# A mixture-of-experts stage: from dense blocks in a dynamic loop to fixed experts, shared overflow blocks and a ring of six

## The chip, the core and the metric

One core of one Trainium2 chip runs one program: an encoder layer for 1024 tokens of width 1024, all of it in float32. The metric is the device time of one execution in microseconds, as the median of several runs.

## The reference

The layer has attention and a state-space branch, a merge, a mixture of experts, a gated embedding and a last norm. The change touches the mixture of experts alone:

```python
scores = sigmoid(xf @ w_router)                    # 1024 tokens, 64 experts
# the best 4 of 8 groups of experts, then the best 8 experts of these
top_w = top_w / sum(top_w) * 2.5
for each expert e:                                  # w_gate, w_up: 1024 x 128; w_down: 128 x 1024
    hid = silu(xf @ w_gate[e]) * (xf @ w_up[e])
    routed += (hid * gate[:, e]) @ w_down[e]
out = routed + shared expert
```

Each token goes to 8 of 64 experts, so there are 8192 pairs of a token and an expert, 128 per expert in the mean. How many an expert gets is known only when the router has run.

## The kernel before

**The plan.** After the router, VectorE gives each pair a place: a block of 128 slots and a slot in it. An expert with n pairs gets ceil(n / 128) blocks, one after the other, and the experts' blocks are packed densely. The place (DEST, L1245) is the expert's first block times 128 plus the pair's position among the expert's pairs. A sum of one-hot products on TensorE (`fill_slots`, L1734, `blk_hot` with MAXB = 128 columns) turns the places into a table of tokens by slot and block. For each block the plan also writes the expert's number and its slot in the weight ring (`rows`), and for each expert the block at which it ends (`ends`).

**The blocks.** Each of five engines walks over the blocks in a loop whose count is read from `ends`:

- POOL: `gather` reads the token numbers of a block and fetches their rows into `xg` (two buffers); `store_y` writes the block's result to `y_rows` in HBM.
- TensorE: `turn_x` (L1789, eight transposes of x), `turn_h` (L1810, one transpose of hid), `gate_up` (L1801, eight matmuls of 128 x 128 by 256 columns) and `down` (L1820, two of 512 columns). A float32 matmul is two passes, each with a weight load of its own in the trace. The order in a step is turn_x(t+1), turn_h(t-1), gate_up(t), down(t-1). gate_up reads expert and ring slot from `rows` into registers, waits for `w_ready` to be past that expert, and addresses the weights by the register.
- VectorE and ScalarE: each copies half of the transposed x (`take_x`) and half of y (`take_y`); ScalarE makes silu, VectorE `hidden` (L1358) and `take_h` (L1365). y has two banks in PSUM, written and read in turn.
- SyncE: the weights. The ring has four slots of 1.5 MB. For each further expert SyncE waits until the last block of the expert that holds the slot is done (`y_made`), issues the load (L405), and waits for the load before it, to count up `w_ready`. One part of `w_ple_gate`, needed after the stage, is loaded with every fourth expert (L400).

The first four experts' weights are loaded early, beside the shared expert's work. When all blocks are done (`moe_done`), POOL gathers each token's eight results from `y_rows`, VectorE adds them with their gates, and the embedding and the last norm follow, tile by tile. Their buffers `h2t`, `pg`, `pT` and one of the pair buffers have their own place in SBUF; most of the pair buffers lie over the weight ring.

Of the kernel before, what the change touches and what calls it, by code (L numbers as in the profile page):

```python
# [18 lines left out]
I32 = mybir.dt.int32  # L19
# [29 lines left out]
MAXB = P  # L49
AHEAD = 3  # L50
SKIP = 4096
RING = 4
# [55 lines left out]
def build(nc, A, out):  # L108
# [29 lines left out]
    with ctx:  # L138
# [105 lines left out]
        ends = sb("ends", [P, E + 2], I32)  # L244
# [4 lines left out]
        wsg = sb("wsg", [P, NC, 2, SH])  # L249
        wsd = sb("wsd", [P, 2, D])  # L250
# [10 lines left out]
        cnt = sb("cnt", [P, 6, E])  # L261

# [11 lines left out]
        h2t = sb("h2t", [P, 4, D])  # L274
        pg = sb("pg", [P, 2, D])
        pT = sb("pT", [P, 2, T])
        yhigh = sb("yhigh", [P, D])
# [5 lines left out]
        ylow = nc.alloc_sbuf_tensor_at("ylow", [P, 2 * TOPK - 4, D], F32, offset=at["wexp"])  # L283
        ypair = [ylow[:, n, :] for n in range(2 * TOPK - 4)] + [lp[:, n, :] for n in range(3)] + [yhigh[:]]
# [10 lines left out]
        def _(sp_):  # L295
# [75 lines left out]
            for e in range(RING):  # L371
                dma(wexp[:, e, :], A["w_exp"][e]).then_inc(S(f"ld_w{e}"), 16)
# [13 lines left out]
            for e in range(RING - 1):  # L386
                sp_.wait_ge(S(f"ld_w{e}"), 16)
                sp_.nop().then_inc(S("w_ready"), 1)
# [5 lines left out]
            for i in range(4):  # L394
                dma(h2t[:, i, :], h2_tiles[i]).then_inc(S(f"ld_e{i}"), 16)
            wpg_parts = wpg[:].rearrange("p c n -> p (c n)").rearrange("p (q n) -> p q n", q=E // RING)
            dma(wpg_parts[:, 0, :], A["w_ple_gate"][0]).then_inc(S("ld_last"), 16)
            with sp_.Fori(1, E // RING) as q:

                dma(wpg_parts[:, bass.ds(q, 1), :].rearrange("p a n -> p (a n)"),  # L400
                    A["w_ple_gate"][bass.ds(q, 1)].rearrange("q p n -> p (q n)")).then_inc(S("ld_last"), 16)
                for r in range(RING):
                    last = sp_.value_load(ends[0:1, bass.ds(RING * q + (r - RING), 1)], min_val=0, max_val=MAXB)
                    sp_.wait_ge(S("y_made"), last + 1)
                    dma(wexp[:, r, :], A["w_exp"][bass.ds(RING * q + r, 1)].rearrange("e p n -> p (e n)"))\  # L405
                        .then_inc(S(f"ld_w{r}"), 16)
                    k = (r - 1) % RING
                    sp_.wait_ge(S(f"ld_w{k}"), 16 * q + (16 if r >= 1 else 0))
                    sp_.nop().then_inc(S("w_ready"), 1)
            for e in range(E - 1, E):  # L410
                sp_.wait_ge(S(f"ld_w{e % RING}"), 16 * (E // RING))
                sp_.nop().then_inc(S("w_ready"), 1)


            out_tiles = out.rearrange("(i p) d -> i p d", p=P)
            for i in range(NT):
                if i + 4 < NT:
                    sp_.wait_ge(S("h3_done"), i + 1)
                    dma(h2t[:, i % 4, :], h2_tiles[i + 4]).then_inc(S(f"ld_e{i % 4}"), 16)
                sp_.wait_ge(S("out_done"), i + 1)  # L420
                dma(out_tiles[i], pg[:, i % 2, :]).then_inc(S(f"st_out{i % 2}"), 16)
# [5 lines left out]
        def _(pool_):  # L427
# [60 lines left out]
            gather(0, 0)  # L488
            gather(1, 1)
            pool_.wait_ge(S("ends_ready"), 1)  # L490
            rounds = pool_.value_load(ends[0:1, E + 1:E + 2], min_val=0, max_val=MAXB // 2 - 2)
            pool_.wait_ge(S("xt_ready"), 1)
            gather(2, 0)
            pool_.wait_ge(S("xt_ready"), 2)
            gather(3, 1)
            for k in range(2):
                pool_.wait_ge(S("xt_ready"), 3 + k)
                gather(4 + k, k)
                store_y(k, k)
            with pool_.Fori(1, pool_.snap(rounds + 1)) as m:  # L500
                for k in range(2):
                    t = 2 * m + (1 + k)
                    pool_.wait_ge(S("xt_ready"), t + 2)
                    gather(t + 3, k)
                    store_y(t - 1, k)
            last = pool_.snap(2 * rounds + 3)
            store_y(last - 1, 0)
            store_y(last, 1)
            pool_.wait_ge(S("gathered0"), 8 * last + 24)
            pool_.wait_ge(S("gathered1"), 8 * last + 24)  # L510
            pool_.wait_ge(S("stored0"), 16 * rounds + 32)
            pool_.wait_ge(S("stored1"), 16 * rounds + 32)
# [6 lines left out]
        def _(act):  # L519
# [27 lines left out]
            act.dma_start(y_rows.rearrange("(b p) d -> p b d", p=P)[:, E:MAXB, :], bcast(const[:, 0:D], 1, MAXB - E))\  # L547
# [130 lines left out]
            act.wait_ge(S("ends_ready"), 1)  # L678
            rounds = act.value_load(ends[0:1, E + 1:E + 2], min_val=0, max_val=MAXB // 2 - 2)

# [12 lines left out]
            def take_y(t, b, turn=None):  # L693
                act.wait_ge(S("y_made"), t + 2)
                if turn is not None:
                    act.wait_ge(S(f"stored{b}"), 16 * turn)
                f(yb[:, b, 0:HALF], psum[:, 5, :], ACT.Copy).then_inc(S("ya"), 1)
# [6 lines left out]
            silu(0, 0, True)  # L704
            for k in range(2):
                t = 1 + k
                take_x(t + 1, k % 2, False)
                silu(t, (1 + k) % 2, t < 2)
                take_y(t - 1, k)
            with act.Fori(1, act.snap(rounds + 1)) as m:  # L710
                for k in range(2):
                    t = 2 * m + (1 + k)
                    take_x(t + 1, k)
                    silu(t, (1 + k) % 2)
                    take_y(t - 1, k, m)
            last = act.snap(2 * rounds + 3)
            silu(last, 1)
            take_y(last - 1, 0, rounds + 1)
            take_y(last, 1, rounds + 1)


            act.wait_ge(S("ld_last"), 16 * (E // RING + 4))
# [27 lines left out]
            def square_of(i):  # L750
# [3 lines left out]
                own.add(f(junk, h2t[:, i % 4, :], ACT.Square, accum_out=stat[:, 0, i:i + 1]))  # L754
# [24 lines left out]
        def _(dve):  # L779
# [377 lines left out]
            def r_(k):  # L1157
                return rt[:, k]
# [65 lines left out]
            for i in range(NT):  # L1224
                own.add(v.scalar_tensor_tensor(out=rt[:, RANK, i, :], in0=rt[:, CUM, i, :], scalar=float(-TOPK * i),
                                               in1=rt[:, SEL, i, :], op0=ALU.add, op1=ALU.mult))

            dve.wait_ge(S("pos_ready"), 1)
            off = (SLOTS - 1) / (2 * SLOTS)
            tsc(cnt[:, 2, :], psum[:, 0, 0:E], 1.0 / SLOTS, ALU.mult, (SLOTS - 1) / SLOTS - off, ALU.add)  # L1230
            pos = psum[:, 3, :].rearrange("p (i e) -> p i e", i=NT)
            own.wait()
            tsc(cnt[:, 2, :], cnt[:, 2, :], ROUND, ALU.add)
            own.wait()


            tsc(cnt[:, 2, :], cnt[:, 2, :], ROUND, ALU.subtract, 1.0, ALU.max)
# [6 lines left out]

            own.add(v.scalar_tensor_tensor(out=r_(DEST), in0=bcast(cnt[:, 4, :], 1, NT), scalar=float(SLOTS),  # L1245
                                           in1=pos, op0=ALU.mult, op1=ALU.add))
# [31 lines left out]
            def block_rows():  # L1278
# [3 lines left out]
                own.add(v.tensor_reduce(blk[:, 0:1], cnt[:, 5, :], AX_X, ALU.add))  # L1282
                own.wait()
                tsc(blk[:, 0:1], blk[:, 0:1], float(E - 1), ALU.min)
                own.wait()
# [686 lines left out]
```

## Time and profile before

| | |
|---|---|
| median of 3 runs | 1863.03 us (1862.38 to 1865.44) |
| the profiled execution | 1876.49 us |
| its span | 1874.7 us |
| granted TensorE clock, mean | 0.942 of full speed |
| busy TensorE, VectorE, ScalarE, POOL | 1704.0, 805.3, 417.4, 298.1 us |
| read from and written to HBM | 233.75 and 99.61 MB |

The profile is of one execution. Its time is the span plus 1.8 us around it, and it is 13.5 us longer than the median of the runs. Matmuls are pipelined, and their ends are modelled: one that is shown as 0.27 us long may start 0.11 us after the one before. "Idle before" is an engine's idle time ahead of an instruction, with what ended it. "To landing" is the time from a DMA's issue to its last byte.

### The profile page before, as it was taken

The numbers are of one execution on the slowest core, as the hardware profiler recorded it, in microseconds if no ns is written. First come the engines' busy times: TensorE is split into PE (matmuls) and PEld (weight loads), VectorE is DVE, ScalarE is ACT, GpSimd is POOL, SyncE is SP. The second block draws the span as 40 slices with busy tenths as digits, with TensorE's granted clock in tenths as the row PEclk, the third lists the DMA queues.
The fourth block names the chain that finished last, engine by engine and source line by source line (L and its number), as shares of the span: only waits on it lengthen the run. The fifth ranks groups of instructions, "written<-read, shape, count | busy, mean of one in ns | idle before, by whom it ended". The sixth has DMA issues, their size and how long they took to land.

```text
span 1874.7 us, 22054 instructions
## 1 busy us (share of the span) xinstructions
PE 1704.0 (91%) x6645; PEld 1145.6 (61%) x6646; DVE 805.3 (43%) x1354; ACT 417.4 (22%) x748; POOL 298.1 (16%) x432
## 2 busy tenths in 40 slices
PE   6998969999999999899849899999998999992997
PEld 5765734444477777455525567777676777762665
DVE  6479485666531111111583222222222222226785
ACT  3111143333411110111100122222221222223434
POOL 0000010000000000000036122222222222225540
PEclk9999579999999999999879999999999999995999
DMA  5691000000111100232601898778888888857881
GB/s 222 267 399 74 0 0 1 1 5 27 56 51 51 42 33 29 112 112 79 269 1 43 324 338 289 282 271 273 327 284 292 308 275 278 304 195 255 287 288 46
DMA packets 75029, 318.41 MB, mean 170 GB/s; under 512 B 14113, under 2 KB 16481, under 8 KB 65377
## 3 DMA queue, kind: packets, MB, share of 16 engines
q1 hardware_dynamic: 30192, 167.74, 25.7%
q0 software_dynamic: 36576, 116.42, 16.7%
q10 hardware_dynamic: 8208, 33.55, 4.5%
q8 instruction: 33, 0.54, 0.1%
q14 instruction: 20, 0.16, 0.0%
HBM read 233.75 MB, written 99.61 MB: 178 GB/s over the span
## 4 chain that ended last, share of the span: by engine, by line
PE 70%; issue 14%; DVE 7%; DMA 6%; POOL 1%; ACT 1%; SPq 0%; POOLq 0%; DVEq 0%; ACTq 0%
PE psum L1801 17%; PE psum L1820 8%; PE psum L1705 6%; PE psum L1630 6%; PE psum L1668 4%; PE psum L1789 4%; PE psum L1682 3%; PE psum L1684 3%; PE psum L1683 3%; PE psum L1755 3%; PE psum L1616 2%; PE psum L1646 2%; DVE h2t L1423 2%; DMA xg<-hn_rows,idx 2%; PE psum L1647 2%
## 5 line engine op out<-in xcount | busy, mean ns | idle before, releaser
L1801 PE MATMUL psum<-wexp,xgT 128*128 x1504 | 357.2, 392 | 20.4 <-issue 7.6
L1801 PEld LDWEIGHTS psum<-wexp,xgT 128*128 128x128 f32 x1504 | 283.8, 194 | 75.3 <-issue 35.7
L523 ACT ACTIVATE lp<-psum 128x128 f32<-128x128 f32 (+1 forms) x188 | 82.2, 437 | 464.7 <-PE psum L1801 324.8
L1820 PE MATMUL psum<-wexp,lp 128*128 x376 | 176.8, 592 | 1.1 <-DVE lp L1365 1.1
L1358 DVE TENSOR_TENSOR lp<-lp,psum 128x128 f32<-128x128 f32 x94 | 27.1, 288 | 326.3 <-ACT lp L523 326.3
L1630 PE MATMUL psum<-pexp,vaug 128*128 128x512 f32 x256 | 131.9, 596 | 0.0
L1789 PEld LDWEIGHTS psum<-const,xg 128*128 128x128 f32 x752 | 88.3, 142 | 61.4 <-issue 61.2
L1705 PE MATMUL psum<-wout,mergedT 128*128 128x512 f32 x256 | 114.2, 606 | 5.3 <-DMA wout<-in_w_out 5.3
L473 POOL DMA_DIRECT2D y_rows<-lp x94 | 53.6, 570 | 380.0 <-DVE lp L1371 199.9
L1371 DVE COPY lp<-psum 128x512 f32<-128x512 f32 x94 | 65.0, 692 | 110.5 <-PE psum L1820 110.5
L465 POOL DMA_INDIRECT xg<-hn_rows,idx x96 | 98.7, 1028 | 83.2 <-POOL idx L461 83.2
L523 ACT ACTIVATE pexp<-psum 128x512 f32<-128x512 f32 x128 | 76.4, 597 | 157.1 <-PE psum L1647 157.1
L1789 PE MATMUL psum<-const,xg 128*128 128x128 f32 x752 | 98.6, 274 | 11.3 <-DMA xg<-hn_rows,idx 8.2
L784 DVE TENSOR_TENSOR sg<-sg,psum 128x512 f32<-128x512 f32 x32 | 20.6, 684 | 201.5 <-ACT sg L523 201.5
L1682 PE MATMUL psum<-xh,wh 128*128 128x512 f32 x256 | 105.9, 414 | 0.0
L1078 DVE TENSOR_REDUCE smax<-psum 128x1 f32<-128x1024 f32 x64 | 78.0, 1224 | 61.5 <-PE psum L1616 61.5
L1820 PEld LDWEIGHTS psum<-wexp,lp 128*128 128x128 f32 x376 | 71.4, 190 | 51.4 <-issue 46.6
L445 POOL MEMSET tab<- 128x3 f32 x1 | 0.1, 105 | 643.3 <-ACT xnT L523 643.3
L1684 PE MATMUL psum<-xl,wh 128*128 128x512 f32 x256 | 99.9, 390 | 0.0
L1683 PE MATMUL psum<-xh,wl 128*128 128x512 f32 x256 | 99.7, 389 | 0.0
L1705 PEld LDWEIGHTS psum<-wout,mergedT 128*128 128x128 f32 x256 | 49.2, 194 | 65.3 <-issue 65.3
L1646 PE MATMUL psum<-QA,KA 128*128 128x512 f32 x128 | 83.2, 650 | 2.2 <-DMA QB<-smaxT 2.2
(271 smaller groups left out, 2517.2 us busy)
## 6 DMA issues: line engine op xcount, KB each, us to landing
wexp<-in_w_exp SPq DMA_DIRECT2D x64, 1536.0 KB, 8.1
y_rows<-lp POOLq DMA_DIRECT2D x94, 512.0 KB, 7.2
y_rows<-const ACTq DMA_DIRECT2D x1, 32768.0 KB, 89.1
wm<-in_w_merge SPq DMA_DIRECT2D x8, 1408.0 KB, 6.1
htile<-in_x SPq DMA_DIRECT2D x8, 512.0 KB, 3.6
h_rows<-htile SPq DMA_DIRECT2D x8, 512.0 KB, 2.6
hn_rows<-hntile SPq DMA_DIRECT2D x8, 512.0 KB, 2.6
h2t<-h_rows SPq DMA_DIRECT2D x8, 512.0 KB, 9.8
```

The costliest lines, as they stand in the source:

```text
L465: pool_.indirect_dma_start(xg[:, b, :], None, hn_rows, bass.IndirectOffsetOnAxis(idx[:, b:b + 1], 0), bounds_check=T - 1, oob_is_err=False ...
L523: return nc.scalar.activation(out_, in_, func, **kw)
L1078: v.tensor_reduce(smax[:, h, i:i + 1], psum[:, b:b + 2, :].rearrange("p k n -> p (k n)"), AX_X, ALU.max).then_inc(S("max_taken"), 1)
L1630: ins = mm(psum[:, 6 + (2 * h + qh) % 2, :], vaug[:, j, h // REP, at:at + 2 * HD], pexp[:, n % 3, :], start=(j == 0), stop=(j == NT - 1))
L1646: mm(o, KA[:, h // REP, keys], QA[:, h, cols], start=True, stop=False)
L1682: mm(o, w_hi, xh[:, c, cols], start=(c == 0), stop=False)
L1683: mm(o, w_lo, xh[:, c, cols], start=False, stop=False)
L1684: ins = mm(o, w_hi, xl[:, c, cols], start=False, stop=(c == NC - 1))
L1705: ins = mm(psum[:, 2 * (i % 2) + nh, :], mergedT[:, c, P * i:P * i + P], wout[:, c, HALF * nh:HALF * nh + HALF], start=(c == 0), stop=(c = ...
L1789: ins = tr(psum[:, c // 4, P * (c % 4):P * (c % 4) + P], xg[:, b, P * c:P * c + P], ident)
L1801: ins = mm(psum[:, 2 + b, 0:2 * F], xgT[:, b, c, :], wexp[:, bass.ds(slot, 1), 2 * F * c:2 * F * c + 2 * F].rearrange("p a n -> p (a n)"), ...
L1820: ins = mm(psum[:, 5 + nh, :], hidT[:, b, :], wexp[:, bass.ds(slot, 1), at:at + HALF].rearrange("p a n -> p (a n)"), start=True, stop=True)
```

## The change

It sets which experts are in which block ahead of time, but for the overflow:

- **Main blocks.** Block 5j + n (n = 0 to 3) is the first 128 pairs of expert 4j + n.
- **Shared blocks.** Block 5j + 4 holds pairs 128 to 159 of the four experts of team j, 32 slots each. Its matmuls run in four groups of columns: stationary 128 x 32, each with the moving weights of its own expert, each into its 32 partitions of the same PSUM bank.
- **Extra blocks.** What an expert has beyond 160 pairs goes to blocks from 80 on, in a dynamic loop over pairs of blocks, two at least. SyncE reads the expert of each from `rows` and loads its weights again, into ring slots 4 and 5.
- The 80 fixed blocks are unrolled on every engine, with static weight slots. The order on TensorE is by pairs of blocks: gate_up twice, then turn_h, turn_x, down for each.
- The ring has six slots. Slots 4 and 5 lie over the shared expert's weights, and are first loaded when that is done. A load waits for the shared block of the team whose slot it takes.
- hid's transpose goes to the free part of gate_up's bank, and y gets two banks per buffer.
- The plan has more arithmetic on the places, and MAXB is 144. `pg`, `pT`, one tile of `h2t` and the pair buffers lie over the ring; that tile is loaded behind `moe_done`.

```diff
-MAXB = P
-AHEAD = 3
+SIDE = 32
+TEAM = 4
+MAIN = E + E // TEAM
+FULL = SLOTS + SIDE
+MAXB = MAIN + T * TOPK // SLOTS
+AHEAD = 4
-RING = 4
+RING = 6
+SPARE = 4
...
@@ SyncE
-            wpg_parts = wpg[:].rearrange("p c n -> p (c n)").rearrange("p (q n) -> p q n", q=E // RING)
-            with sp_.Fori(1, E // RING) as q:
...
-                for r in range(RING):
-                    last = sp_.value_load(ends[0:1, bass.ds(RING * q + (r - RING), 1)], min_val=0, max_val=MAXB)
-                    sp_.wait_ge(S("y_made"), last + 1)
-                    dma(wexp[:, r, :], A["w_exp"][bass.ds(RING * q + r, 1)].rearrange("e p n -> p (e n)"))\
-                        .then_inc(S(f"ld_w{r}"), 16)
-                    k = (r - 1) % RING
-                    sp_.wait_ge(S(f"ld_w{k}"), 16 * q + (16 if r >= 1 else 0))
-                    sp_.nop().then_inc(S("w_ready"), 1)
+            for e in range(RING, E):
+                last = (TEAM + 1) * ((e - RING) // TEAM) + TEAM
+                sp_.wait_ge(S("y_made"), last + 1)
+                dma(wexp[:, e % RING, :], A["w_exp"][e]).then_inc(S(f"ld_w{e % RING}"), 16)
...
+            sp_.wait_ge(S("y_made"), MAIN - TEAM - 1)
+            for k in range(2):
+                load_extra(k, k)
+            rounds = sp_.value_load(ends[0:1, 0:1], min_val=2, max_val=(MAXB - MAIN) // 2)
+            with sp_.Fori(1, rounds) as m:
+                for k in range(2):
+                    sp_.wait_ge(S("y_made"), 2 * m + (MAIN + k - 1))
+                    load_extra(2 * m + k, k)
...
@@ POOL
+            for t in range(MAIN):
+                pool_.wait_ge(S("xt_ready"), t + 3)
+                gather(t + 4, t % 2)
+                store_y(t, t % 2)
...
@@ VectorE, the plan
+            tsc(cnt[:, 2, :], psum[:, 0, 0:E], float(FULL), ALU.subtract, 0.0, ALU.max)
+            tt(r_(DEST), pos, bcast(place[:, AT_MAIN], 1, NT), ALU.add)
+            own.add(v.scalar_tensor_tensor(out=r_(MASKED), in0=pos, scalar=float(SLOTS),
+                                           in1=bcast(place[:, TO_SIDE], 1, NT), op0=ALU.is_ge, op1=ALU.mult))
...
+            tt(r_(DEST), r_(DEST), r_(MASKED), ALU.add)
...
+            own.add(v.scalar_tensor_tensor(out=r_(REPLACED), in0=pos, scalar=float(FULL),
+                                           in1=bcast(cnt[:, 4, :], 1, NT), op0=ALU.is_ge, op1=ALU.mult))
+            own.wait()
+            tt(r_(DEST), r_(DEST), r_(REPLACED), ALU.add)
...
@@ VectorE, the blocks
+            def two_steps(t, turn):
+                early = turn is None
+                hidden(t, 0, early)
+                take_h(t, 0, early)
+                hidden(t + 1, 1, early)
+                take_x(t + 2, 0)
+                take_h(t + 1, 1, early)
+                take_y(t, 0, turn)
+                take_x(t + 3, 1)
+                take_y(t + 1, 1, turn)
...
@@ TensorE
-            def gate_up(t, b, early=False):
-                expert = pe.value_load(rows[0:1, bass.ds(t, 1)], min_val=0, max_val=E - 1)
-                slot = pe.value_load(rows[1:2, bass.ds(t, 1)], min_val=0, max_val=RING - 1)
-                pe.wait_ge(S("w_ready"), expert + 1)
+            def gate_up(t, b, weights, early=False):
...
+                n = SLOTS // len(weights)
                 for c in range(NC):
+                    for q, slot in enumerate(weights):
+                        own_rows = slice(n * q, n * q + n)
+                        ins = mm(psum[own_rows, 2 + b, 0:2 * F], xgT[:, b, c, own_rows],
+                                 wexp[:, slot, 2 * F * c:2 * F * c + 2 * F], start=(c == 0), stop=(c == NC - 1))
...
+            def weights_of(t):
+                team, n = t // (TEAM + 1), t % (TEAM + 1)
+                experts = [TEAM * team + n] if n < TEAM else [TEAM * team + k for k in range(TEAM)]
+                for e in experts[-1:]:
+                    pe.wait_ge(S(f"ld_w{e % RING}"), 16 * (e // RING + 1))
+                return [e % RING for e in experts]
...
+            for t in range(0, MAIN, 2):
+                weights = []
+                for k in range(2):
+                    weights.append(weights_of(t + k))
+                    gate_up(t + k, k, weights[k], t == 0)
+                for k in range(2):
+                    turn_h(t + k, k)
+                    turn_x(t + 2 + k, k, t // 2 + 1)
+                    down(t + k, k, weights[k], t == 0)
...
+            with pe.Fori(1, rounds) as m:
+                t = 2 * m + (MAIN - 2)
+                for k in range(2):
+                    pe.wait_ge(S(f"ld_w{SPARE + k}"), 16 * m + 16 * loads[k])
+                    gate_up(t + k, k, [SPARE + k])
```

## Rows read from the trace of the kernel before

**Rows 1.** The page: busy tenths of TensorE and of DMA in 40 slices of the span.
```profile
PE   6998969999999999899849899999998999992997
...
DMA  5691000000111100232601898778888888857881
```
**Rows 2.** Windows: stretch, length, busy PE, PEld, DVE, ACT, POOL, granted clock, DMA share, GB/s.
```profile
1092.00:1690.00 598.00, 574.06 (x2584) 427.18 (x2583) 166.88 (x358) 131.40 (x269) 159.24 (x266) 0.99 0.81 285
1100.00:1200.00 100.00, 97.23 (x443) 72.75 (x442) 28.03 (x60) 22.08 (x45) 27.77 (x48) 1.00 0.88 320
```
**Rows 3.** Timeline of TensorE (start, length): first and last gate_up, last down.
```profile
1052.88 5.82 PE L1801 MATMUL psum<-wexp,xgT 128*128 x16
...
1680.81 3.72 PE L1801 MATMUL psum<-wexp,xgT 128*128 x16 [1.03 <-issue]
...
1687.42 1.98 PE L1820 MATMUL psum<-wexp,lp 128*128 x4 [1.07 <-DVE lp L1365]
```
**Rows 4.** The page's groups: the costliest one.
```profile
L1801 PE MATMUL psum<-wexp,xgT 128*128 x1504 | 357.2, 392 | 20.4 <-issue 7.6
```
**Rows 5.** Timeline of TensorE: a step without a wait.
```profile
1390.78 3.71 PE L1801 MATMUL psum<-wexp,xgT 128*128 x16
1394.33 1.88 PE L1820 MATMUL psum<-wexp,lp 128*128 x4
1396.05 1.04 PE L1789 MATMUL psum<-const,xg 128*128 128x128 f32 x8
1396.92 0.27 PE L1810 MATMUL psum<-const,lp 128*128 128x128 f32 x1
1397.11 3.72 PE L1801 MATMUL psum<-wexp,xgT 128*128 x16
```
**Rows 6.** Timeline of TensorE: gate_ups around two waits (the third row is cut by the window).
```profile
1334.34 3.72 PE L1801 MATMUL psum<-wexp,xgT 128*128 x16
...
1343.57 5.40 PE L1801 MATMUL psum<-wexp,xgT 128*128 x16 [1.02 <-DVE xgT L1352]
...
1351.56 0.69 PE L1801 MATMUL psum<-wexp,xgT 128*128 x2
...
1436.51 3.72 PE L1801 MATMUL psum<-wexp,xgT 128*128 x16 [0.30 <-issue]
...
1447.68 6.42 PE L1801 MATMUL psum<-wexp,xgT 128*128 x16 [0.97 <-DVE xgT L1352]
...
1456.72 3.50 PE L1801 MATMUL psum<-wexp,xgT 128*128 x15
```
**Rows 7.** Windows: the stretch around the first of these waits.
```profile
1339.80:1347.50 7.70, 5.11 (x19) 4.16 (x20) 1.58 (x3) 1.19 (x2) 1.78 (x3) 0.78 1.01 418
```
**Rows 8.** Timeline of TensorE: narrow stationary tiles early in the kernel, and full-width passes.
```profile
86.99 0.31 PE L1523 MATMUL psum<-cblk,bbz 128*32 128x32 f32 x4
87.23 0.41 PE L1524 MATMUL psum<-cblk,vp 128*128 128x32 f32 x2
...
105.50 3.71 PE L1548 MATMUL psum<-Ug,wsu 128*64 128x128 f32 x64 [0.78 <-ACT wsu L523]
...
976.71 0.61 PE L1734 MATMUL psum<-blk_hot,slot_hot 128*128 128x128 f32 x4
```
**Rows 9.** Tile wexp, the 60 loads from 1066 us on: issue to landing.
```profile
DMA to landing us min/median/max: 7.1/8.0/11.2
```
**Rows 10.** DMA from 1050 to 1690 us.
```profile
DMA packets 40967, 184.82 MB, mean 289 GB/s; under 512 B 9430, under 2 KB 10454, under 8 KB 33283
```
**Rows 11.** DMA from 1092 to 1118 us.
```profile
DMA packets 1571, 9.27 MB, mean 357 GB/s; under 512 B 243, under 2 KB 243, under 8 KB 1071
```
**Rows 12.** Tile xg, the 94 gathers: issue to landing.
```profile
DMA to landing us min/median/max: 2.1/6.7/13.1
```
**Rows 13.** Timeline of VectorE: the plan's chain up to DEST.
```profile
934.27 0.22 DVE L787 TENSOR_SCALAR cnt<-psum 128x64 f32<-128x64 f32 x1 [0.94 <-PE psum L1750]
...
935.57 0.69 DVE L1245 SCALAR_TENSOR_TENSOR rt<-cnt,psum 128x512 f32<-128x512 f32 x1
```

More of the change, by code:

```diff
@@ L703, in _ @@
                 act.wait_ge(S(f"st_h2{k}"), 16 * (NT // 2))
-            silu(0, 0, True)
-            for k in range(2):
[L706 to L722, printed above, removed]
+            for t in range(0, MAIN, 2):
+                for k in range(2):
+                    silu(t + k, k, t == 0)
+                for k in range(2):
+                    take_x(t + 2 + k, k)
+                    take_y(t + k, k, t // 2 if t else None)
+            act.wait_ge(S("ends_ready"), 1)
+            rounds = act.value_load(ends[0:1, 0:1], min_val=2, max_val=(MAXB - MAIN) // 2)
+            with act.Fori(1, rounds) as m:
+                t = 2 * m + (MAIN - 2)
+                for k in range(2):
+                    silu(t + k, k)
+                for k in range(2):
+                    take_x(t + 2 + k, k)
+                    take_y(t + k, k, m + (MAIN // 2 - 1))
+            first = act.snap(2 * rounds + (MAIN - 2))
+            for k in range(2):
+                silu(first + k, k)
+            for k in range(2):
+                take_y(first + k, k, rounds + (MAIN // 2 - 1))
+            act.wait_ge(S("ld_last"), 16 * (2 * NC + 4))
             for c in range(NC):
@@ L1823, in down @@
                 ins.then_inc(S("y_made"), 1)
-            pe.nop().then_inc(S("y_made"), 1)
+            def weights_of(t):
[4 more added lines that the diff above has]
+                return [e % RING for e in experts]
+            loads = [len(range(SPARE + k, E, RING)) for k in range(2)]
@@ L1827, in _ @@
             turn_x(0, 0, 0, True)
             turn_x(1, 1, 0)
-            gate_up(0, 0, True)
-            for k in range(2):
-                t = 1 + k
-                turn_x(t + 1, k, 1)
-                turn_h(t - 1, k, t == 1)
-                gate_up(t, (1 + k) % 2, t < 2)
-                down(t - 1, k, t == 1)
-            with pe.Fori(1, pe.snap(rounds + 1)) as m:
-                for k in range(2):
-                    t = 2 * m + (1 + k)
-                    turn_x(t + 1, k, m + 1)
-                    turn_h(t - 1, k)
-                    gate_up(t, (1 + k) % 2)
-                    down(t - 1, k)
@@ new lines, in _ @@
+            pe.wait_ge(S("ends_ready"), 1)
+            rounds = pe.value_load(ends[0:1, 0:1], min_val=2, max_val=(MAXB - MAIN) // 2)
+            with pe.Fori(1, rounds) as m:
+                t = 2 * m + (MAIN - 2)
+                for k in range(2):
+                    pe.wait_ge(S(f"ld_w{SPARE + k}"), 16 * m + 16 * loads[k])
+                    gate_up(t + k, k, [SPARE + k])
+                for k in range(2):
+                    turn_h(t + k, k)
+                    turn_x(t + 2 + k, k, m + MAIN // 2)
+                    down(t + k, k, [SPARE + k])
@@ L1852, in _ @@
+            first = pe.snap(2 * rounds + (MAIN - 2))
+            for k in range(2):
+                pe.wait_ge(S(f"ld_w{SPARE + k}"), 16 * rounds + 16 * loads[k])
+                gate_up(first + k, k, [SPARE + k])
+            for k in range(2):
+                turn_h(first + k, k)
+                down(first + k, k, [SPARE + k])
+            pe.wait_ge(S("ld_last"), 16 * (2 * NC + 4))
             for k in range(4):
```

235 lines of the change are left out of this document (112 added, 123 removed).

## The prediction, made before the changed kernel was run

> **What bounds the kernel.** I read the page first: TensorE is busy in nine tenths of a span of 1874.7 us, and in the second half of the span the DMA engines are too [rows 1]. The table by stage shows where the change acts: from 1092 to 1690 us TensorE is busy for 574 of 598 us, at a granted clock of 0.99, beside a DMA share of 0.81, which is 0.88 in its busiest part [rows 2]. This is the expert stage. Its first gate_up starts at 1052.88, its 94th at 1680.81, and the last down ends at 1689.40 [rows 3], 93 steps of 6.75 us in the mean. The costliest group there has 1504 matmul passes, 16 for each of 94 blocks [rows 4]: 94 blocks of 128 slots are run, dense or not.
>
> A good step, from one gate_up to the next, is 6.33 us (1390.78 to 1397.11): 3.55 to the start of down, 1.72 for down, 1.06 for eight transposes of x and one of hid [rows 5]. TensorE has no gap in it. 93 such steps are 589 us; the other 39 us are waits. The large ones behind the start are two gathers that came late. One made gate_up 5.40 us long instead of 3.72, at a granted clock of 0.78 in that stretch [rows 6, 7]; from the gate_up before it to the one after it are 17.22 us instead of 2 x 6.33, a loss of 4.6. The other, with a gate_up of 6.42, lost 20.21 - 12.66 = 7.5 [rows 6]. So the bound is TensorE's instruction stream, with DMA close behind.
>
> **Fewer blocks.** The reference's routing, worked out for its inputs, gives 64 experts 87 to 174 rows each: 30 have over 128, 7 over 160, none over 256. Before: 64 + 30 = 94 blocks, as the trace shows. After: 64 main blocks, 16 shared ones (32 slots for each of four experts), and 7 extra, which the loop by pairs makes 8. That is 88 blocks, 6 fewer.
>
> **A shared block.** It issues four times the passes, each with 32 stationary columns: 128 for gate_up, of 256 moving columns, and 32 for down. It costs a full block only if four column groups run at once. Before has two-way packing in L1548, where two halves of 64 columns alternate: 64 passes of 128 moving columns in 3.71 us; less the 0.27 that one pass is drawn long [rows 5], 63 spacings in 3.44 us, 55 ns each [rows 8]. Four full-width passes of 128 moving columns (L1734) take 0.61, so (0.61 - 0.27)/3 = 113 ns each [rows 8]. So two groups did overlap fully, and TensorE issued a weight load and a matmul every 55 ns. A quarter of gate_up's full pass (3.55/16 = 222 ns) is 56 ns, the same pace. In L1523 four passes with 32 stationary columns, all in one group, fit in 0.24 us between full-width neighbours [rows 8]: a load of 32 columns is no limit, nor is the change of width. I take 0.3 us per shared block for four changes of width, 16 x 0.3 = 5 us. Bounds: nothing, or, if four groups overlap only as two did, 5.27 us more per block, 84 us in all.
>
> The Trainium skill (TensorE: Matmul & The Clock Gate, "Measured speedup vs the span model") has three column groups of 32 at 2.38 times, not 3; by that ratio a shared block would cost 5.27 x (3/2.38 - 1) = 1.4 us more, 22 us in all, an estimate from that page. The trace's two-way case shows no such loss, at 55 ns against half of 113.
>
> **Order on the engines.** TensorE now runs gate_up, gate_up, then turn_h, turn_x, down twice. silu and hidden of the first block lie under the second gate_up (3.55 us); take_h (0.28) lies under the eight transposes (about 0.9); take_x lies under down. Y has a bank pair per buffer, so nothing waits for its copies. The slot and expert loads from registers leave the main blocks; the small gaps of 0.2 to 0.7 us in other steps go. I take 6.33 for every step from the fifth block on.
>
> **Weights.** Before, each expert's load is issued as that expert's last block ends. Now the wait on y_made is for the shared block of the team, and four loads leave in one burst. A load lands 7.1 to 11.2 us after its issue, median 8.0 [rows 9]. Let the burst leave at 0, at the end of the shared block's down. If that block is first of its pair, the second block's turn_h, turn_x and down (2.8) and one gate_up (3.55) pass, and the next gate_up, 6.4 us in, is the one that needs the first load: 8.0 + 0.1 - 6.4 = 1.7 us of wait, or 0.7 at 7.1 and 4.9 at 11.2. If it is second of its pair the deadline is 12.6 and there is none. The shared blocks are at 4, 9, 14, ...; eight with a next team are even: 8 x 1.7 = 14 us (bounds 6 and 39). Later loads of a burst have 15, 28 and 32 us. Behind the waiting gate_up on TensorE stand the second block's turn_h and the next turn_x, and the gathers that it releases.
>
> **DMA.** 60 loads of 1536 KB are 94 MB and stay. Stores fall by 6 x 0.52 = 3 MB, the gathered rows are the same 8192, and eight extra blocks reload 12.6 MB: 184.8 MB become about 195 [rows 10]. In the main part a team asks for 6.3 (weights) + 2.1 (rows) + 2.6 (stores) + 0.35 MB = 11.3 MB in 5 x 6.33 us: 357 GB/s. The stage's 285 GB/s came at a share of 0.81, which scales to 352 [rows 2]. But for 26 us from 1092 the trace held 357 GB/s, with no late gather in it [rows 11]. So the demand is at the edge, not shown beyond it. A gather starts 10.6 us ahead of its transposes for the even block and about 9.2 for the odd, where now it was 10.0 for each; the median landing is 6.7 and the longest 13.1 [rows 12]. I take three late ones at 6.0, the mean of 4.6 and 7.5: 18 us. Bounds: 9 for two of the cheap kind, and 36 for six.
>
> **Extra blocks.** The first pair of extras is loaded ahead. Each later pair waits on y_made of the pair before: its load lands 0.5 + 7.1 after that down in a queue with little else, where TensorE has 2.8 us of work. So 4.8 us idle, and then a gate_up at low clock, 5.4 to 6.4 instead of 3.72 [rows 6], some 2.0 more. A round of 12.7 becomes 12.7 + 4.8 + 2.0 = 19.5. Three rounds: 58.5 us. Bounds: 48 (a load in 6 us, clock kept) and 70.
>
> **Planner.** On VectorE the chain from the counts to DEST is critical: 934.27 to 936.26, after 0.94 us of waiting [rows 13]. After: some 11 small operations more ahead of the wait, 2.1 us by operations of about 0.2 such as the first of these rows, less the 0.94: +1.2; behind it five operations of 512 elements at 0.7 instead of one, and two more small ones, 5.2 instead of 2.0: +3.2. The one-hot table grows from 128 to 144 columns: 128 passes x 16 columns x 113/128 ns = 1.8 us on TensorE. Sum +6. Bounds 3 and 8. The tail after moe_done works on moved tiles in the same order; the one load that moves behind it (h2t[3]) is used only by the fourth tile: nothing.
>
> **The sum**, from the first gate_up to the last down's end. Before: 1689.40 - 1052.88 = 636.5 us. After: to the fifth gate_up 5.8 + 3.6 + 2 x 2.8 + 12.7 + 1.5 (half a wait at the crowded start) = 29; 76 steps x 6.33 = 481; shared blocks 5; weights 14; gathers 18; the first two extras 12.7, three rounds 58.5. Together 618. That is 18 less; with the planner's 6, 12 less. On the profiled execution's 1876.49 us this is 1864; it lies 13.5 us above the median of the runs, 1863.03, so the median becomes 1851.
>
> **Rivals.**
> - *As forecast*, 0.47: 1838 to 1859.
> - *The column groups overlap less than the halves did* (ends slower), 0.15. From 0.75 us more per shared block on, the 12 us are gone. Four groups need four moving streams, which no row shows. At 1.6 us more (a quarter and a bit): +26, 1877; with two at once 1935. The page's ratio above gives 1873.
> - *DMA becomes the bound*, 0.17. The stage's 195 MB take my 618 us at 316 GB/s; if bursts keep the queues from holding more than 300, 650 us, +32: 1883. For it: 285 was the mean, and gathers landed in 13.1 in the crowded start. Against it: 357 held for 26 us.
> - *The waits hide each other*, 0.11: a wait for weights gives the gathers time, so weights 6 and gathers 9, extras 52: 1827.
> - *It all but cancels*, 0.10: two more late gathers, or a planner at 8 and rounds of 22: 1859 to 1867.
>
> Measurement tells some 0.2% (3.7 us) from no change. Faster than 1859.3: 0.47 + 0.11 and a little of the last, less the forecast's own upper edge: 0.58. Slower than 1866.8: 0.15 + 0.17, less what of them stays small: 0.30. Same: 0.12. The range has to reach the other cases: 1827 at the low end, 1885 at the high, which leaves out two-way overlap and a heavy DMA bound. The likeliest case's own range is 1838 to 1859.
>
> **What would show it.** 88 blocks; gate_up of a shared block in 3.6 to 3.8 us for 128 passes; a wait for wexp of 1 to 3 us at every second team's third block; three idle stretches of about 5 us, with a lower clock, at the end of the stage; two or three gathers late. Wrong if shared blocks take over 6.3 us in all, if steps between them exceed 6.6, or if another input draws more extras.

## The result: slower by 1.4%, outside the forecast's range

The changed kernel takes 1889.80 us (median of 4 runs, 1887.52 to 1891.40), beside 1864.24 us (4 runs, 1862.38 to 1866.08) for the kernel before: a ratio of 1.0141, interval 1.0124 to 1.0159. I had forecast 1851 us (1827 to 1885), and faster.

The page of the kernel after: busy tenths of TensorE and of DMA, and between them the granted clock. They look much as in [rows 1]; new are the two 7s of TensorE at slices 35 and 36, where the extra blocks are, with a dip of DMA and then of the clock beside them.

```profile
PE   6998969999999999899749899998998899772997
...
PEclk9999589999999999999869999999999999986999
DMA  5691000000201010322601878877977877656881
```

The timeline of TensorE at the fixed points (start, length): the first gate_up, the pair with the fifth block, the first pair of extra blocks, the three later pairs, the last down. It answers to [rows 3].

```profile
1055.48 7.07 PE L1831 MATMUL psum<-wexp,xgT 128*128 128x256 f32 x32
...
1083.74 0.64 PE L1831 MATMUL psum<-wexp,xgT 128*32 128x256 f32 x8
...
1631.47 7.17 PE L1831 MATMUL psum<-wexp,xgT 128*128 128x256 f32 x32
...
1650.21 9.05 PE L1831 MATMUL psum<-wexp,xgT 128*128 128x256 f32 x32 [6.17 <-DMA wexp<-in_w_exp]
...
1670.91 8.94 PE L1831 MATMUL psum<-wexp,xgT 128*128 128x256 f32 x32 [6.24 <-DMA wexp<-in_w_exp]
...
1691.50 8.89 PE L1831 MATMUL psum<-wexp,xgT 128*128 128x256 f32 x32 [6.25 <-DMA wexp<-in_w_exp]
...
1703.36 1.98 PE L1849 MATMUL psum<-wexp,lp 128*128 128x512 f32 x4 [0.38 <-DVE lp L1392]
```

(1083.74 is cut by its window.) The stage takes 1705.34 - 1055.48 = 649.9 us instead of 636.5, though it has 88 blocks: three pairs of extras stand behind waits of 6.2 us, each followed by a gate_up pair at a lower clock (9.05 us at a granted clock of 0.79 for the first, instead of 7.07).

The main part is the 547.7 us from 1083.74 to 1631.47. Its clean steps are shorter than forecast, the lost time is in waits. First a stretch with a shared block in it and a late gather behind:

```profile
1258.66 7.21 PE L1831 MATMUL psum<-wexp,xgT 128*128 128x256 f32 x80
...
1269.64 1.92 PE L1849 MATMUL psum<-wexp,lp 128*32 128x512 f32 x16
1271.49 7.17 PE L1831 MATMUL psum<-wexp,xgT 128*128 128x256 f32 x32
...
1281.20 0.27 PE L1837 MATMUL psum<-const,lp 128*128 128x128 f32 x1
1284.65 1.29 PE L1818 MATMUL psum<-const,xg 128*128 128x128 f32 x8 [3.17 <-DMA xg<-hn_rows,idx]
1285.73 3.42 PE L1849 MATMUL psum<-wexp,lp 128*128 128x512 f32 x4
```

A main block and a shared one (16 + 64 passes of gate_up) take 1271.49 - 1258.66 = 12.83 us, two blocks at 6.4. Then turn_x of the second block of the pair waits 3.17 us for its rows, and the down behind it takes 3.42 us instead of 1.88. The queues of POOL and of SyncE in front of that wait (two answers, the issues of the gathers and of the weight burst):

```profile
1268.11 1.03 POOL L478 DMA_INDIRECT xg<-hn_rows,idx  x1 [0.85 <-POOL idx L474]
1270.36 0.57 POOL L486 DMA_DIRECT2D y_rows<-lp  x1 [1.22 <-DVE lp L1398]
...
1271.98 1.03 POOL L478 DMA_INDIRECT xg<-hn_rows,idx  x1 [0.85 <-POOL idx L474]
```
```profile
1271.62 1.03 SPq L407 DMA_DIRECT2D wexp<-in_w_exp  x2
...
1273.32 1.32 SPq L407 DMA_DIRECT2D wexp<-in_w_exp  x2
```

The first gather has a quiet start. The second leaves 3.9 us later, behind a store and together with four weight loads. It lands 12.6 us after its issue; its transposes would have started 9.5 us after it. Over the stage the list of waits says how often (total, times, longest):

```profile
PEld psum L1818 <- DMA xg<-hn_rows,idx: 44.4, 22, 4.1
...
PE psum L1831 <- DMA wexp<-in_w_exp: 36.8, 11, 6.2
PE psum L1818 <- DMA xg<-hn_rows,idx: 32.9, 18, 3.6
```

Two of the 18 are in the first pair of the stage. The other 16, 29.8 us, all belong to the second block of a pair. Landings of the gathers and then of the weight loads from 1090 to 1600 us, where the trace gives the former for the second gathers alone (before, over the stage: 6.7 and 8.0 in the median, [rows 12, 9]):

```profile
DMA to landing us min/median/max: 4.2/10.9/14.7
```
```profile
DMA to landing us min/median/max: 7.5/15.1/23.6
```

Windows of the same stretch (busy PE, PEld, DVE, ACT, POOL, granted clock, DMA share, GB/s), and the DMA's bytes from 1050 to 1700 us, which answer to [rows 2, 10]:

```profile
1090.00:1600.00 510.00, 466.06 (x2910) 321.86 (x2909) 132.71 (x285) 104.58 (x213) 126.71 (x212) 0.97 0.81 312
```
```profile
DMA packets 40492, 194.97 MB, mean 300 GB/s; under 512 B 8615, under 2 KB 9639, under 8 KB 31746
```

So there were four candidates: the bursts, the packing of the shared blocks, a DMA system at its limit, and gathers whose lead is shorter than what they now take.

### The profile page after: what moved, and what is told of

Read it like the earlier page. It is cut to its first block, busy times and chain, and to the rows that moved or that the text cites. A ratio compares the mean times of both kernels' runs of the same rounds, so it can differ in the third digit from the quotient of the medians.

```text
span 1889.4 us, 19579 instructions
## 1 busy us (share of the span) xinstructions
PE 1673.9 (89%) x7431; PEld 1093.8 (58%) x7431; DVE 798.5 (42%) x1341; ACT 409.1 (22%) x730; POOL 290.3 (15%) x414
## 4 chain that ended last, share of the span: by engine, by line
PE 59%; DMA 15%; issue 14%; DVE 8%; POOL 2%; ACT 0%; SPq 0%; POOLq 0%; DVEq 0%
PE psum L1831 10%; DMA xg<-hn_rows,idx 10%; PE psum L1736 6%; PE psum L1661 6%; PE psum L1849 5%; PE psum L1699 4%; PE psum L1715 3%; PE psum L1713 3%; PE psum L1714 3%; DMA wexp<-in_w_exp 3%; PE psum L1818 3%; PE psum L1647 2%; PE psum L1677 2%; PE psum L1786 2%; PE psum L1678 2%
## 5 line engine op out<-in xcount | busy, mean ns | idle before, releaser
L1831 PE MATMUL psum<-wexp,xgT 128*128 128x256 f32 (+1 forms) x2176 | 330.0, 388 | 36.8 <-DMA wexp<-in_w_exp 36.8
L1831 PEld LDWEIGHTS psum<-wexp,xgT 128*128 128x128 f32 (+1 forms) x2176 | 257.1, 157 | 125.2 <-issue 53.7
L1849 PE MATMUL psum<-wexp,lp 128*128 128x512 f32 (+1 forms) x544 | 173.5, 610 | 0.8 <-DVE lp L1392 0.8
L533 ACT ACTIVATE lp<-psum 128x512 f32<-128x512 f32 (+1 forms) x176 | 77.0, 438 | 435.1 <-PE psum L1831 310.9
L1818 PE MATMUL psum<-const,xg 128*128 128x128 f32 x704 | 94.7, 279 | 35.3 <-DMA xg<-hn_rows,idx 32.9
L1392 DVE COPY lp<-psum 128x128 f32<-128x128 f32 x88 | 25.7, 292 | 213.2 <-PE psum L1837 213.2
L1818 PEld LDWEIGHTS psum<-const,xg 128*128 128x128 f32 x704 | 80.1, 143 | 54.3 <-DMA xg<-hn_rows,idx 44.4
L795 DVE TENSOR_TENSOR sg<-sg,psum 128x512 f32<-128x512 f32 x32 | 20.6, 684 | 201.5 <-ACT sg L533 201.5
L478 POOL DMA_INDIRECT xg<-hn_rows,idx x90 | 92.7, 1030 | 77.1 <-POOL idx L474 73.3
L1089 DVE TENSOR_REDUCE smax<-psum 128x1 f32<-128x1024 f32 x64 | 78.0, 1224 | 61.6 <-PE psum L1647 61.6
L1398 DVE COPY lp<-psum 128x512 f32<-128x512 f32 x88 | 60.4, 687 | 67.1 <-PE psum L1849 43.0
L1849 PEld LDWEIGHTS psum<-wexp,lp 128*128 128x128 f32 (+1 forms) x544 | 58.1, 157 | 50.9 <-issue 49.2
```

The costliest lines, as they stand in the source:

```text
L478: pool_.indirect_dma_start(xg[:, b, :], None, hn_rows, bass.IndirectOffsetOnAxis(idx[:, b:b + 1], 0), bounds_check=T - 1, oob_is_err=False ...
L533: return nc.scalar.activation(out_, in_, func, **kw)
L1089: v.tensor_reduce(smax[:, h, i:i + 1], psum[:, b:b + 2, :].rearrange("p k n -> p (k n)"), AX_X, ALU.max).then_inc(S("max_taken"), 1)
L1818: ins = tr(psum[:, c // 4, P * (c % 4):P * (c % 4) + P], xg[:, b, P * c:P * c + P], ident)
L1831: ins = mm(psum[own_rows, 2 + b, 0:2 * F], xgT[:, b, c, own_rows], wexp[:, slot, 2 * F * c:2 * F * c + 2 * F], start=(c == 0), stop=(c == ...
L1849: ins = mm(psum[own_rows, 4 + 2 * b + nh, :], hidT[:, b, own_rows], wexp[:, slot, at:at + HALF], start=True, stop=True)
```

## The experiments

Ratios are against runs of the kernel before on the same chip: 1864.48 us for the first four, 1864.83 for the next four, 1866.81 for the last three. The changed kernel was not run again beside them: a difference to it is taken from its 1889.80 us, and is uncertain by the 2 or 3 us by which the kernel before moved between these groups (1864.24 to 1866.81).

**Pace the weight loads.** The first of four loads still waits for the team's last block, the others wait for one, two and three blocks more.

```diff
-                last = (TEAM + 1) * ((e - RING) // TEAM) + TEAM
+                last = (TEAM + 1) * ((e - RING) // TEAM) + TEAM + (e - RING) % TEAM
```


> The four loads of a team leave one block apart instead of together; bytes, order on TensorE and packing stay as in the changed kernel. Burst theory (gathers are late because four loads of 1536 KB start beside them): the median landing of the gathers falls from 10.0 us to about 7, that of the weights from 14.4 to about 9, most of the 33 us of gather waits go, and the time falls by 20 to 35 us, to 1855 to 1870. Bytes theory (the main part asks for more than the DMA engines move, however spread): waits move from gathers to weights, and the time stays within 6 us of 1890. Packing theory (the shared blocks cost what was lost): no change.

Measured: 1901.44 us, ratio 1.0190 (1.0157 to 1.0222), 12 us slower than the changed kernel. The loads now land in 9.5 us in the median instead of 15.1, and gather waits fall from 32.9 to 27.0 us, but the waits for weights rise from 36.8 to 49.6:

```profile
PE psum L1831 <- DMA wexp<-in_w_exp: 49.6, 18, 6.3
PE psum L1818 <- DMA xg<-hn_rows,idx: 27.0, 14, 3.6
```

Neither theory had this time. The burst is not the main cause: most gather waits stay without it, the second gathers still land in 11.0 us in the median, and the early issue that the burst gives is worth more than its crowding costs.

**Both gathers ahead of both stores** on POOL, so that the second gather is issued 2.7 us after the first instead of 3.9 or more.

```diff
-            for t in range(MAIN):
-                pool_.wait_ge(S("xt_ready"), t + 3)
-                gather(t + 4, t % 2)
-                store_y(t, t % 2)
+            for t in range(0, MAIN, 2):
+                for k in range(2):
+                    pool_.wait_ge(S("xt_ready"), t + k + 3)
+                    gather(t + k + 4, k)
+                for k in range(2):
+                    store_y(t + k, k)
```


> In the main part POOL issues both gathers of a pair ahead of both stores, so the odd block's gather leaves about 2 us earlier, and the stores later. Burst theory: the late gathers are those beside a burst, the even ones as often as the odd, and are late by 3 to 5 us, so the time falls by 0 to 10 us. Order theory (the odd gather has only about 9 us until its transposes in the new order, and that is what is missed): it falls by 15 to 30 us.

Measured: 1869.28 us, ratio 1.0034 (1.0013 to 1.0055), 20 us less than the changed kernel.

```profile
PE psum L1833 <- DMA wexp<-in_w_exp: 37.4, 13, 6.3
PE psum L1820 <- DMA xg<-hn_rows,idx: 19.0, 15, 2.5
```

Gather waits fall by 13.9 us, and the mean clock of the stretch from 1090 to 1600 us is 0.99 instead of 0.97. The kernel moves the same bytes, at 327 GB/s instead of 312 in this stretch. The second gathers land in 9.6 us instead of 10.9. A microsecond or two decide many waits.

**Shared blocks at full width.** One group of 128 columns with one expert's weights in place of four groups of 32.

```diff
-                    weights.append(weights_of(t + k))
+                    weights.append(weights_of(t + k)[-1:])
```


> Leaves out the packing: a shared block runs one set of full-width matmuls with the weights of the team's last expert for all 128 slots, so 16 passes instead of 64 in gate_up and 4 instead of 16 in down. Loads, gathers and stores stay. Burst and bytes theories: four column groups overlap fully, so the time stays within 4 us of the changed kernel's. Packing theory: it falls by 15 us or more.

Measured: 1893.55 us, ratio 1.0154 (1.0119 to 1.0188): the same as the changed kernel within the runs. The steps do get shorter. The pair with the first shared block takes 12.31 us here (the second row is cut by its window):

```profile
1080.74 7.07 PE L1831 MATMUL psum<-wexp,xgT 128*128 128x256 f32 x32
...
1093.05 3.19 PE L1831 MATMUL psum<-wexp,xgT 128*128 128x256 f32 x14
```

With packing, five pairs, two of them with a shared block, take 2 x 12.84 + 3 x 12.40 = 62.9 us instead of 5 x 12.31 = 61.6. That is 0.66 us per shared block, 10.6 us in all; but gather waits here are 45.4 us instead of 32.9, and take it back. The rival of weak overlap falls. In this trace both gathers of a pair have a landing time, 9.4 us for the first and 10.6 for the second in the median: the first ones are slower than in the kernel before (6.6 in this stretch) too, but have a microsecond more.

**No reload for the later extras** (their loads left out; they run on the first pair's weights, and the output is wrong).

```diff
-            with sp_.Fori(1, rounds) as m:
-                for k in range(2):
-                    sp_.wait_ge(S("y_made"), 2 * m + (MAIN + k - 1))
-                    load_extra(2 * m + k, k)
```


> Leaves out the weight loads of the second, third and fourth pair of extra blocks: these run on the first pair's weights and wait for no load. Prices the three stretches at the stage's end in which TensorE waits for a load with no work (rounds of 18.7, 20.7 and 20.6 us against 12.7). All theories: 20 to 24 us less than the changed kernel, about 1868, if those waits are what the rounds cost; if other waits (stores, gathers) stand right behind them, 10 us or less.

Measured: 1864.35 us, ratio 0.9990 (0.9967 to 1.0013), 25 us less. Rounds of extras last 12.31 us (1653.83 to 1666.14):

```profile
1653.83 7.07 PE L1826 MATMUL psum<-wexp,xgT 128*128 128x256 f32 x32
...
1666.14 7.07 PE L1826 MATMUL psum<-wexp,xgT 128*128 128x256 f32 x32
```

Three reloads in the open cost 8.3 us each, wait and clock together.

**Both cures at once**: gathers ahead of stores, and the extras in rounds of four blocks, whose weights alternate between ring slots 4, 5 and 0, 1, so that each pair loads while the other runs.

```diff
+            sp_.wait_ge(S("y_made"), MAIN)
+            for k in range(2):
+                load_extra(2 + k, k)
+            fours = sp_.value_load(ends[0:1, 0:1], min_val=1, max_val=(MAXB - MAIN) // 4)
+            with sp_.Fori(1, fours) as m:
+                for j in range(2):
+                    for k in range(2):
+                        sp_.wait_ge(S("y_made"), 4 * m + (MAIN - 3 + 2 * j + k))
+                        load_extra(4 * m + (2 * j + k), SPARE + k if j == 0 else k)
```


> Gathers first, as in the run before, and the extra blocks in fours: pairs alternate between ring slots 4, 5 and 0, 1 (free since the last shared block), so each pair's weights are loaded while the pair before computes. Order theory (late odd gathers and unprepared extra pairs are all that keeps the change from gaining): the gains of the two single runs add, 20 + 25 us less than the changed kernel, about 1845, 19 us faster than before. If the two overlap, about 1860.

Measured: 1844.04 us, ratio 0.9897 (0.9843 to 0.9951). The gains of 20 and 25 us add up to the 46 measured, and the kernel is faster than the one before.

**Stores issued by ScalarE**, on a queue of their own.

```diff
+                store_y(t, 0)
+                take_y(t + 1, 1, t // 2 if t else None)
+                store_y(t + 1, 1)
```


> The changed kernel with its stores issued by ScalarE in place of POOL, so no gather stands behind a store in POOL's order, and the stores are in a queue of their own. Order theory: at least what gathers first gave, 20 us less than the changed kernel, about 1869, and a gather median of 8.6 us or less. If instead the gathers are late because stores, gathers and loads of a pair are in flight together, the landing stays at 10 us and the gain is that of the earlier issue alone, 10 to 20 us.

Measured: 1882.52 us, ratio 1.0103 (1.0049 to 1.0157): 7 us less than the changed kernel, not 20, and with 1874.65 to 1890.68 us in its four runs even the 7 are not clear of noise. The trace is of the fastest of them. The stores are out of the gathers' queue (q0 now has only the gathers, q10 the stores, from 1090 to 1600 us), but a second gather still takes 10.7 us in the median, and 23.7 us of waits remain in 20 places:

```profile
q0 software_dynamic: 10368, 30.10, 18.6%
q10 hardware_dynamic: 10368, 37.75, 18.2%
...
xg<-hn_rows,idx POOLq DMA_INDIRECT x72, 10.7
```

So to stand behind a store in one queue is not what makes a gather slow. The Trainium skill (DMA: Bandwidth & Descriptors, "Queues, rings and completion order") has each engine take turns between the queue rows that have work for it, packet by packet; a store in a row of its own then still takes its turns from the gather. The unchanged landing agrees with that.

**Stores by ScalarE with the extras in fours.**

```diff
-                    for k in range(2):
-                        store_y(4 * m + (MAIN - 4 + 2 * j + k), k)
```


> Stores by ScalarE and extra blocks in fours together. Order theory: 1835 to 1850. If the run with ScalarE's stores gains nothing over gathers first, the same as the run with the extras ahead.

Measured: 1857.97 us, ratio 0.9967 (0.9941 to 0.9993): worse than the order on POOL with the same extras by 14 us. That is outside the 1835 to 1850 expected. It confirms the run before.

**The fast version at full width** (the packing left out of the fifth experiment's kernel, by the same edit as above).

> Gathers first and extras ahead, and leaves out the packing: a shared block runs one set of full-width matmuls with the last expert's weights. Prices the packing where TensorE waits less: pairs with a shared block are 12.82 us against 12.31 without packing in the profiles so far, 0.51 us for each of 16, so 8 us less than the packed twin if TensorE is the bound there, and 0 to 4 if waits for gathers and weights take it back.

Measured: 1843.45 us, ratio 0.9882 (0.9834 to 0.9930), no gain over 1844.04. Its gather waits are 29.7 us in 22 places instead of 19.5 in 16. What the packing costs on TensorE the gathers use anyway.

**Four buffers of gathered rows** in the fifth experiment's kernel. Two more lie over `xnT`, and a gather goes out two blocks sooner.

```diff
+        xrow = [xg[:, 0, :], xg[:, 1, :], xnT[:, NC - 2, :], xnT[:, NC - 1, :]]
...
-                    pool_.wait_ge(S("xt_ready"), t + k + 3)
-                    gather(t + k + 4, k)
+                    pool_.wait_ge(S("xt_ready"), t + k + 1)
+                    gather(t + k + 4, (t + k) % 4)
```


> The run with the extras ahead, with four buffers for gathered rows (two more over xnT, which is dead by then). A gather leaves up to two blocks earlier, about 19 us ahead of its transposes instead of 9 to 11; bytes, bursts and TensorE's order stay. Lead theory (the pair order makes gathers land later, 9 to 11 us in the median, against a lead that stayed at 9 to 11): the 16 gather waits (19.5 us and the low clock behind them) go, and 15 to 30 us with them, to 1815 to 1830. Bytes theory: the DMA engines are full, so the time moves into waits for weights and falls by less than 8 us.

Measured: 1810.90 us, ratio 0.9698 (0.9660 to 0.9737), 33 us less than with two buffers and 56 us less than the kernel before. On POOL and TensorE, a pair of gathers and the transposes that read them:

```profile
1150.12 1.07 POOL L483 DMA_INDIRECT xnT<-hn_rows,idx  x1 [0.88 <-POOL idx L479]
...
1152.26 1.01 POOL L483 DMA_INDIRECT xnT<-hn_rows,idx  x1 [0.86 <-POOL idx L479]
```
```profile
1164.98 3.72 PE L1848 MATMUL psum<-wexp,xgT 128*128 128x256 f32 x16 [1.42 <-DMA wexp<-in_w_exp]
...
1168.65 1.04 PE L1835 MATMUL psum<-const,xnT 128*128 128x128 f32 x8
...
1171.35 1.04 PE L1835 MATMUL psum<-const,xnT 128*128 128x128 f32 x8
```

The lead is 18.5 and 19.1 us here, with a wait for weights in it (16.6 and 17.4 in the median from 1090 to 1600 us). TensorE never waits for a gather in the whole stage; eight waits for weights are left, 11.7 us. Landings (of every second pair of gathers) and windows from 1090 to 1600 us:

```profile
DMA to landing us min/median/max: 3.7/9.8/17.9
```
```profile
1090.00:1600.00 510.00, 498.27 (x3193) 351.55 (x3192) 146.90 (x317) 114.98 (x237) 140.40 (x234) 0.99 0.89 345
```

The gathers are as slow as before this edit (9.8 us, 9.3 in the fifth experiment), at 345 GB/s in place of 330 there and 312 in the changed kernel. So 312 GB/s was no limit of the DMA; the gathers were asked for too late for the landing that they now had.

**Lighter weight loads** in the changed kernel: the loads of the main part bring 1024 KB instead of 1536 (the part for down is left out, down runs on the first experts' weights, and the output is wrong). The extras' loads stay whole.

```diff
-                dma(wexp[:, e % RING, :], A["w_exp"][e]).then_inc(S(f"ld_w{e % RING}"), 16)
+                dma(wexp[:, e % RING, 0:NC * 2 * F], A["w_exp"][e][:, 0:NC * 2 * F])\
+                    .then_inc(S(f"ld_w{e % RING}"), 16)
```


> The changed kernel, and leaves out down's part of each weight load in the main part, so that a load is 1024 KB, not 1536 (down runs on the first experts' weights): 30 MB less, the same bursts, order and buffers. If the bytes in flight beside the gathers make them late: the gather median falls from 10.9 to 8 us or less, gather waits to 10 us or less, and the time falls by 25 to 45 us. If it is the order by pairs alone (two gathers and two stores within 5 us): the median stays above 9.5, and only the 15 us of waits for weights go.

Measured: 1844.21 us, ratio 0.9887 (0.9846 to 0.9928), 46 us less than the changed kernel. Waits for weights are 14 us shorter (22.7 instead of 36.8), waits for gathers 17 (15.8 in 13 places instead of 32.9 in 18; 10 or less was expected). Landings of the second gathers and windows, 1090 to 1600 us:

```profile
DMA to landing us min/median/max: 3.3/7.6/12.0
```
```profile
1090.00:1600.00 510.00, 486.94 (x3139) 339.19 (x3137) 144.92 (x310) 114.32 (x232) 139.61 (x234) 1.00 0.74 277
```

So how long a gather takes hangs on the bytes that are moved beside it: 7.6 us instead of 10.9 in the same order, and here most land inside their 9.5 us.

**More bytes in the kernel before**: 512 KB more behind each of its 60 loads, 31 MB in all, and four such loads ahead of them, read by nobody.

```diff
+                    dma(xnT[:, r, :], A["w_exp"][bass.ds(RING * q + r, 1)].rearrange("e p n -> p (e n)")[:, 0:T])\
+                        .then_inc(S(f"ld_d{r}"), 16)
```


> The kernel before, with a load of 512 KB more behind each of its 60 weight loads, into a dead region: 31 MB more, 291 to about 340 GB/s if the time stays, so more than the changed kernel's main part moves (312). Bytes theory: the kernel before gets late gathers and slow weights as the changed one did, and 20 to 40 us longer. Order theory: with a block at a time it takes the bytes with few late gathers, and is within 10 us of the kernel before.

Measured: 1889.91 us, ratio 1.0117 (1.0075 to 1.0159), 23 us slower than the kernel before. From 1090 to 1600 us it moves 339 GB/s at a share of 0.91. Landings there (of every second gather), and what gate_up (L1808) and turn_x (L1796) wait for:

```profile
DMA to landing us min/median/max: 3.1/7.8/12.7
```
```profile
PE psum L1808 <- DVE xgT L1359: 17.2, 18, 1.6
PE psum L1796 <- DMA xg<-hn_rows,idx: 8.0, 7, 2.6
PE psum L1808 <- SPq L414: 7.6, 3, 6.7
```

The third row is the wait for weights, 6.7 us of it in one place early in the stage. The 23 us lie inside the range of the bytes theory and not within the 10 of the order theory: the old order suffers too. But with 7.8 us at 339 GB/s its gathers land sooner than the second gathers of the changed kernel at 312 (10.9). Rate alone doesn't give the landing; two gathers, two stores and a burst bunched into one pair's step do the rest. Which of these counts how much stays open.

## Why the prediction was wrong

The stage by its own terms. "Clean" is 22 pairs at 12.40 and 16 with a shared block at 12.84. The weights' share is that of the kernel with four row buffers: its main part, from 1082.64 to 1577.39, is 494.8 us, 16.6 over clean, and no gather is late in it. What the changed kernel's 547.7 us have above these 494.8 is put down to the gathers.

| | forecast | measured |
|---|---|---|
| planner, ahead of the stage | +6 | 1055.48 - 1052.88 = +2.6 |
| start to the fifth block | 29 | 28.3 |
| 76 steps and what shared blocks add | 481 + 5 | 478.2 |
| waits for weights | 14 | 16.6 |
| late gathers | 18 | 52.9 |
| extras | 12.7 + 58.5 | 1705.34 - 1631.47 = 73.9 |
| stage | 618 | 649.9 |

- **The step that failed** is "three late ones at 6.0", with its bound of six. I set the gathers' old landing, median 6.7, against the new leads of 10.6 and 9.2 us. The leads were about right (9.5 for the second), the landing was not: 10.9 in the median for the second gather, so that 16 of them were late in the main part, not three, at 3.3 us each instead of 6.0. The clue was in hand: I had worked out a demand of 357 GB/s and a burst of four loads, and asked only whether the bytes fit, not how much longer each transfer takes beside the others. Of the 52.9 us, 29.8 are gather waits and 6.5 are weight waits beyond those of the kernel with four buffers (18.2 against 11.7). The rest, 16.6, is the same work taking longer, at a lower granted clock. The main part of both, changed kernel first, in windows as above:

```profile
1083.74:1631.47 547.73, 499.61 (x3165) 344.18 (x3164) 141.99 (x304) 111.94 (x228) 136.25 (x228) 0.97 0.80 310
```
```profile
1082.64:1577.39 494.75, 483.02 (x3166) 338.94 (x3165) 141.62 (x304) 110.86 (x228) 136.81 (x228) 0.99 0.88 342
```

- **The second miss is in the base.** I carried the 13.5 us by which the profiled execution before lay above its median over to the new kernel. The changed kernel's profiled execution, 1891.4 us, lies 1.6 above its median. With stage +32, planner -3.4, tail -1.2 (184.1 instead of 185.3) and this +12, 1851 becomes 1890. The two costly late gathers of [rows 6], 12.1 us together, would account for the excess of that one execution; no run shows that its companions lacked them. The 39 executions of that kernel beside the experiments took 1857.83 to 1875.64 us, all less than the profiled one.
- **Fewer blocks, steps:** 88 blocks, as forecast. A clean block is 6.2 us instead of 6.33.
- **Shared blocks:** I miscounted their passes, 64 and 16 instead of 128 and 32 (the priced pace, 56 ns for a quarter-width pass, was that of 64). Full overlap of the four groups, as forecast, but 0.66 us each instead of 0.3. By the ratio of the Trainium skill (TensorE: Matmul & The Clock Gate, "Measured speedup vs the span model"), 2.38 for three groups, it would have been 1.4 by estimate; the trace's 0.66 lies between.
- **Weights:** eight waits, at every second team, as worked out.
- **Extras:** rounds of 18.7, 20.7 and 20.6 us for 19.5; the waits of 6.2 us were longer than the 4.8 I took.
- **Planner:** +2.6, below my bound of 3. On VectorE the operation behind the last sum of DEST (L1259 before, L1301 now) starts at 939.24 instead of 936.3 ([rows 13] end at 935.57 + 0.69), 3.0 later; the part ahead of the wait for TensorE was hidden by the 0.94 us of idle time and by an earlier start.

```profile
939.24 0.69 DVE L1301 TENSOR_TENSOR oh<-rt,const 128x512 f32<-128x512 f32 x1
```

- **The rivals:** "DMA becomes the bound" gave 650 us of stage at 300 GB/s, and 649.9 us at 300 GB/s is what came. A ceiling there is still not the cause: the same kernel with earlier gathers and extras moves 345 GB/s in the main part. The low rate was the result of the waits. The bytes have their part all the same: with a third less in each load the same order took 46 us less. They act through the landings, 10.9 us instead of 7.6 for the second gathers and 15.1 instead of 11.5 for the weights. "The waits hide each other" is true on a small scale: the packing's 10.6 us vanish in the gathers' waits.

## To carry to other kernels

A transfer's landing time belongs to the order in which it was measured: before an order is changed so that transfers are bunched, ask by how much each lead exceeds the landing time under the new load, and not only whether the bytes fit. Where a prefetch is late, more buffers are the strong cure; here two more gave 33 us and the order of two issues 20. A rate that agrees with a supposed ceiling proves no ceiling until a kernel with longer leads has failed to pass it.

## What the runs showed of the hardware

- Four column groups of 32, each with moving data of its own, run as fast as one of 128 but for 0.66 us per block of 80 passes.
- The second gather of a pair, 512 KB, takes 7.6 us in the median beside loads of 1024 KB (277 GB/s) and 10.9 beside loads of 1536 (312 GB/s), in the same order of issue; with the stores in another queue it took 10.7.
- The stage's DMA rate reached 345 GB/s over 510 us, at a share of 0.89.
- After 6.2 us of idle time two gate_ups take 8.9 to 9.05 us instead of 7.07; the granted clock was 0.79 in the first such case. Three such waits with what follows them cost 25 us, where I had 3 x 6.8 = 20.
